# Three of four convolution taps of the RG-LRU as float32 products with diagonal matrices on TensorE

## The edit

In windows 0 to 10, TensorE multiplies three shifted views of the projected x by diagonal 128 by 128 matrices of the tap weights, float32, summing in one PSUM bank per ct; VectorE adds the bank to the first tap in one operation. GpSimd builds the diagonals of a slot (12 of them) in iterations -3, 1 and 5. The banks are those of the gates' matmuls, so each side now waits for the other. Projections and convolutions alternate in TensorE's program; the norm's matmuls, the next block's first two projections and the next gates stand behind all of them.

```diff
+        DG = arena[:, xro_o:xro_o + 3 * 12 * 128].rearrange("p (k c t o) -> p k c t o", k=3, c=4, t=3)
...
+        def on_pe(w):
+            return 0 <= w < NS - 1
... GpSimd, ahead of the load of x for block i + 4
+                if i in (-3, 1, 5):
+                    s = (i + 3) // 4
+                    pool.wait_ge(ident.s, ident.at("f32"))
+                    pool.wait_ge(wx.s, wx.at("all"))
+                    pool.wait_ge(wx2.s, wx2.at("all"))
+                    for ct in range(4):
+                        for tp in range(3):
+                            cwo = PPL["cw"][0] + (s * 4 + ct) * 4 + tp
+                            ins = pool.tensor_scalar(out=DG[:, s, ct, tp, :], in0=IDF, scalar1=PP[:, cwo:cwo + 1], scalar2=None, op0=ALU.mult)
+                    ins.then_inc(dg.s, dg.tick(s))
... TensorE, gates(w, cts)
+                    if ct < 2 and on_pe(w):
+                        pe.wait_ge(conv.s, conv.at(w, 2 * ct + 1, 0))
... TensorE
+            def convolve(w, ct):
+                kw = wins[w][1]
+                if ct == 0:
+                    if w == W0[kw]:
+                        pe.wait_ge(dg.s, dg.at(kw))
+                    pe.wait_ge(halo.s, halo.at(w))
+                    pe.wait_ge(pj_out.s, pj_out.at(w, 3))
+                if w >= 1:
+                    pe.wait_ge(g_t.s, g_t.at(w - 1, 2 + ct // 2, 1))
+                for tp in range(3):
+                    ins = pe.matmul(ps[4 + ct], lhsT=DG[:, kw, ct, tp, :], rhs=tap_src(w, ct, tp), start=(tp == 0), stop=(tp == 2))
+                ins.then_inc(cv_mm.s, cv_mm.tick(w, ct))
...
-                    proj(i + 2, range(2, 6))
+                for ct in range(4):
+                    if 0 <= i + 2 < KB:
+                        proj(i + 2, [2 + ct])
+                    if on_pe(i + 1):
+                        convolve(i + 1, ct)
... VectorE, taps(w, ct)
+                if on_pe(w):
+                    dve.wait_ge(tap0.s, tap0.at(w, ct))
+                    dve.wait_ge(cv_mm.s, cv_mm.at(w, ct))
+                    dve.tensor_tensor(out=out, in0=out, in1=ps[4 + ct], op=ALU.add).then_inc(conv.s, conv.tick(w, ct, 0))
+                    return
```

More of the change, by code:

```diff
@@ L360, in _write @@
         rope, sine, rtab, kr_e, car, halo = (sig(n) for n in ("rope", "sine", "rtab", "kr_e", "car", "halo"))
-        conv, xcb, g_mm, g_t, g_e, g_s, g_i, g_b, scan, hf_out, lo_w, lo_sq, mixl, gelu, tap0 = (
-            sig(n) for n in ("conv", "xcb", "g_mm", "g_t", "g_e", "g_s", "g_i", "g_b", "scan", "hf_out", "lo_w", "lo_sq", "mixl", "gelu", "tap0"))
+        conv, xcb, g_mm, g_t, g_e, g_s, g_i, g_b, scan, hf_out, lo_w, lo_sq, mixl, gelu, tap0, dg, cv_mm = (
+            sig(n) for n in ("conv", "xcb", "g_mm", "g_t", "g_e", "g_s", "g_i", "g_b", "scan", "hf_out", "lo_w", "lo_sq", "mixl", "gelu", "tap0", "dg", "cv_mm"))
         b_init, wqa, kt_rope = (sig(n) for n in ("b_init", "wqa", "kt_rope"))
@@ L928, in pe_stage_a @@
                     gates(i, (2, 3))
-                if 0 <= i + 2 < KB:
-                    proj(i + 2, range(2, 6))
+                for ct in range(4):
[3 more added lines that the diff above has]
+                        convolve(i + 1, ct)
                 for u in norms(i):
```

## The program it belongs to

```python
proj = h @ w_in
xr = proj[..., :OFF_Y]
xf = depthwise_conv(xr, lru_conv_w[0], lru_conv_b[0], CONV_WIDTH - 1, 0)
xb = depthwise_conv(xr, lru_conv_w[1], lru_conv_b[1], 0, CONV_WIDTH - 1)
hf = rg_lru(xf, ...)   # two block-diagonal products, sigmoids, exp, sqrt, then a scan
hb = rg_lru(xb, ..., True)
# depthwise_conv: out[t] = b + sum over four taps of x[t + k] * w[k], per channel, float32
```

## Baseline

| | |
|---|---|
| median of 3 runs | 2678.91 us |
| the profiled execution | 2675.75 us |
| its span on the slowest core | 2673.8 us |
| PE busy over the span | 2121.4 us, 79% |
| VectorE (DVE) busy | 1720.8 us, 64% |
| ScalarE (ACT) busy | 1977.2 us, 74% |
| GpSimd (POOL) busy | 290.3 us, 11% |
| VectorE's taps (L1761), 264 operations | 192.8 us, 732 ns each |

### One profiled run, no edit

How to read it: one execution, slowest core, us unless ns; L and a number is a source line. 1 busy time by engine, 2 the same in 40 slices (tenths; PEclk the granted TensorE clock), 3 DMA queues, 4 the chain that set the end, 5 groups by cost and what they waited for, 6 DMA issues and landing times.

```text
span 2673.8 us, 40214 instructions; the slowest of 8 cores (2668.7 to 2673.8 us)
## 1 busy us (share of the span) xinstructions
PE 2121.4 (79%) x11271; PEld 922.2 (34%) x11482; DVE 1720.8 (64%) x2896; ACT 1977.2 (74%) x2455; POOL 290.3 (11%) x330
## 2 busy tenths in 40 slices
PE   4655656562179899999898999999967779999997
PEld 1222222220044333334343434333333334555542
DVE  3898889889745454535455454523355469899987
ACT  4877878688489898999898999988857655444431
POOL 1222323333200000000000000000000000100000
PEclk9877778785589999999999999999989889999999
DMA  8322232311210000000000000032010213233313
GB/s 154 46 38 40 32 36 32 49 19 26 39 17 1 1 1 1 1 1 1 1 2 1 1 1 1 1 65 102 2 24 1 24 27 46 25 43 45 40 17 126
DMA packets 91062, 75.68 MB, mean 28 GB/s; under 512 B 55394, under 2 KB 78050, under 8 KB 90852
## 3 DMA queue, kind: packets, MB, share of 16 engines
q0 software_dynamic: 81680, 46.54, 14.1%
q1 hardware_dynamic: 9172, 26.56, 3.1%
HBM read 111.24 MB, written 8.39 MB: 45 GB/s over the span
## 4 chain that ended last, share of the span: by engine, by line
PE 55%; DVE 22%; issue 13%; ACT 6%; DVEq 1%; DMA 1%; POOL 1%; SPq 0%; ACTq 0%; POOLq 0%
PE psum L1071 16%; PE psum L1083 15%; PE psum L1285 9%; DVE arena L1761 5%; PE psum L1297 4%; DVE arena L1877 3%; PE psum L908 3%; PE psum L1202 2%; ACT arena L1518 2%; DVE arena L2238 2%; PE psum L1158 1%; PE psum L923 1%; DMA arena<-posk 1%; PE psum L1130 1%; ACT arena L1541 1%
## 5 line engine op out<-in xcount | busy, mean ns | idle before, releaser
L1518 ACT ACTIVATE arena<-psum,arena 128x1024 bf16<-128x1024 f32 x1024 | 1062.7, 1112 | 104.5 <-PE psum L1071 99.9
L1071 PE MATMUL psum<-arena 128*128 128x512 bf16 x2005 | 604.4, 381 | 20.9 <-ACT arena L1518 6.8
L1083 PE MATMUL psum<-arena 128*128 128x512 bf16 x1969 | 595.6, 380 | 21.3 <-DVE arena L1993 15.0
L1648 ACT ACTIVATE arena<-psum,arena 128x410 f32<-128x410 f32 (+1 forms) x220 | 150.7, 692 | 263.2 <-PE psum L1285 230.6
L1285 PE MATMUL psum<-arena 128*128 128x412 bf16 (+1 forms) x1760 | 325.6, 340 | 5.3 <-DVE arena L2238 2.6
L2238 DVE SCALAR_TENSOR_TENSOR arena<-psum,arena 128x410 f32<-128x410 f32 (+1 forms) x440 | 273.6, 641 | 44.4 <-ACT arena L1648 19.3
L1071 PEld LDWEIGHTS psum<-arena 128*128 128x128 bf16 x2048 | 164.0, 96 | 352.0 <-issue 281.6
L908 PE MATMUL psum<-arena 128*128 128x512 bf16 (+1 forms) x989 | 253.3, 410 | 30.0 <-DVE arena L1726 15.7
L1083 PEld LDWEIGHTS psum<-arena 128*128 128x128 bf16 x2048 | 173.8, 97 | 194.6 <-issue 39.0
L1285 PEld LDWEIGHTS psum<-arena 128*128 128x128 bf16 x1760 | 171.9, 98 | 152.9 <-issue 15.9
L1761 DVE SCALAR_TENSOR_TENSOR arena<-arena 128x512 f32<-128x512 f32 (+2 forms) x264 | 192.8, 732 | 25.5 <-DVE arena L1739 3.9
(11 more groups left out here) (262 smaller groups left out, 2628.4 us busy)
## 6 DMA issues: line engine op xcount, KB each, us to landing
arena<-xt POOLq DMA_DIRECT2D x20, 1024.0 KB, 10.6
arena<-w_up POOLq DMA_DIRECT2D x44, 256.0 KB, 5.3
arena<-xo SPq DMA_DIRECT2D x16, 512.0 KB, 7.5
out<-arena SPq DMA_DIRECT2D x16, 512.0 KB, 6.4
arena<-w_down POOLq DMA_DIRECT2D x5, 1024.0 KB, 11.3
arena<-w_in SPq DMA_DIRECT2D x1, 3072.0 KB, 34.3
arena<-w_in SPq DMA_DIRECT2D x1, 2048.0 KB, 14.8
arena<-w_mem_kv POOLq DMA_DIRECT2D x1, 2048.0 KB, 17.6
```

What stands on the lines that cost most here:

```text
L1071: ins = pe.matmul(ps[2 * (i % 2) + half], lhsT=kt[:, t * 128:(t + 1) * 128], rhs=qt[:, q0 + 512 * half:q0 + 512 * (half + 1)], start=True, ...
L1083: ins = pe.matmul(ps[4 + half], lhsT=vv3[:, t, :], rhs=PT[i % 4][:, 512 * half:512 * (half + 1)], start=(t == 0), stop=(t == NKT - 1))
L1518: act.activation(out=PT[i % 4], in_=psum[:, b:b + 1024], func=AF.Exp, scale=RK[h % 2][:, i % NKT:i % NKT + 1]).then_inc(ex.s, ex.tick(i))
L1648: act.activation(out=c_[:, 0:n], in_=ps[(2 * it + s) % 5][:, 1:n + 1], func=AF.Identity, scale=PP[:, fwo + 3 * chn + 1:fwo + 3 * chn + 2], ...
```

## Expected

The prediction took a first-stage window's chain to be bound by TensorE's projections and convolutions after the change: 2.2 us more in eleven windows, 24 us, plus 2 us for diagonals, on 2679 gives 2705 us, between 2680 and 2738 us.

## Timing with the edit

Change in run time: +1.3%.

With the change the kernel takes 2713.75 us (median of 4 runs) where it took 2678.76 us: a ratio of 1.0127, 95% interval 1.0107 to 1.0146, some 34 us slower.

The account below looks back on a forecast made before the run.

Parts of the forecast that it names:

- The mechanism: In eleven first-stage windows TensorE's projections and products take the place of VectorE's taps on the chain, ending 2.2 us later.
- the first windows: Windows 0 and 1, counted among the eleven changed windows of the first stage at the same 2.2 us more each.
- The price of a product: On TensorE, each float32 product is two instructions at 0.43 us, 0.86 us together; three taps take about 2.6 us.
- the dearer case that the prediction named: On TensorE, if float32 weight loads are not hidden, windows lose up to 6 us and the time is 2745 us.
- The loss per window: In each of eleven first-stage windows VectorE is done near 222.9 us instead of 220.7 us: 2.2 us more.
- GpSimd's diagonals ahead of a load: At the kernel's start, building the diagonals on GpSimd ahead of a load of x adds some 2 us.
- The way out that the prediction named: Shorter TensorE idle before a window keeps the clock high; gates and third projection about 2.7 us faster per window, near 2677 us.

## Looking back

### Why the prediction was right

The prediction was 2705 us, slower by 26 us; measured were 2713.75 us, about 34 us slower, of which 30 us arose in the first stage and 4 us in attention. The mechanism held, and two terms, the first windows and attention, were sized too small.

- **Main cause: the float32 products stand on TensorE in series with the projections, at the place on the chain where VectorE's taps stood, and last longer.** In the windows of the first stage (512 tokens each) the chain after the change is TensorE's: a projection of 1.74 us and three products of 2.58 us for each group of 128 channels (ct), 4.32 us, where VectorE had needed 3.0 us for an evacuation and three taps. With products of the same number, in the same places, with the same waits, but in bfloat16, the kernel took 2656.99 us instead of 2713.75 us. So the length of the products, not the hand-over between engines or the shared banks, made it slower; with such short products, which leave out the lower halves of their factors, the change was a gain of 22 us.
- **The price of a product was right.** It was taken from another float32 matmul of the trace, 0.43 us per instruction and 0.86 us per product. Three took 2.58 us, weight loads included, so the dearer case that the prediction named, weight loads that are not hidden and 2745 us, did not come. A projection's bfloat16 matmul of the same size takes 1.74 / 8 = 0.22 us at the same clock, a quarter. The Trainium skill says the same of the passes: by its page FP8 and Floating Point Precision, section TensorE Precision Notes, true float32 takes four passes through the array; this case's trace agrees with 0.86 against 0.22 us.
- **The loss per window was right once the pipeline was full.** Expected were 2.2 us in each window; the starts of the scans on one core show 21.1 us in nine, 2.3 us each. With two products instead of three TensorE took 0.86 us less per ct, those nine windows lost only 0.3 us each (mean of the cores), and the time fell to 2693.15 us.
- **The first windows were mis-sized.** The sum gave windows 0 and 1 the same 2.2 us each and added 2 us for GpSimd's diagonals ahead of a load, 6.4 us in all. The diagonals took 7.0 us of GpSimd and delayed nothing on the chain: the first projection on it began at 46.05 us on core 5, at 46.91 us before, with the start set by the load of the positions. So that term was nothing. But the first scan came 9.0 us later (9.7 us on the mean of the cores), which is more than twice the 4.4 us of the two windows; that the 2 us reckoned wrongly filled part of the difference is luck. In the iteration that convolves window 0 there are no gates and no scan yet: the chain runs through all four groups of projection and products, then the norm's matmuls, two projections and the first gates, all on TensorE, where it ran over VectorE's taps before. GpSimd's first taps of window 1 began at 88.08 us there, 82.12 us before.
- **Attention was left out of the sum.** It takes 4 us longer on the mean of the cores, although its code is the same. The trace shows the granted clock at half at some boundaries between heads where it had been full: 24.3 us at the low level on the mean of the cores after, 14.5 us before. With bfloat16 products and with two products attention was as long (1174.6 and 1174.9 us on the mean, against 1170.2 us before) in one profiled execution each, so it does not hang on the length of the products. Why the change makes these drops more frequent stays open.
- **The way out that the prediction named did not open, and would not have sufficed.** It said that a clock that stayed high over TensorE's idle time ahead of a window would give back 2.7 us per window and end near 2677 us (2.7 us in eleven windows are 30 us, which gives 2675 us). The clock still fell in the wake of this gap: the third projection of the block, the first on the window's chain, took 3.39 us where the next took 1.74 us. With the gap filled by idle matmuls the clock stayed nearly full (0.98 on the mean of windows 1 to 9 on one core, where it had been 0.88) and the kernel took 2696.29 us, 1.6 us less per window. The two pairs of gate matmuls ahead of that projection gained little: the second waits for ScalarE and starts about 1.16 us after the first whether a pair takes 1.01 us or 0.59 us. On the clock the Trainium skill states, on its page TensorE: Matmul & The Clock Gate, section What's actually happening, that "the default state is throttled, and activity releases the throttle"; the trace agrees, with a granted clock of 0.50 in this projection and 1.00 in the next.

### What to carry to other kernels

Moving work off the engine that a chain runs through pays only if the engine that receives it reaches the same point sooner. Lay the receiver's whole program between the two hand-overs end to end, with its clock as granted there: 66 us of VectorE's busy time were saved, and the kernel lost 34 us. Reckon the windows in which the pipeline fills separately: here the first two lost 9.0 us, the nine after them 2.3 us each. And tell what a low clock costs from what a change costs: filling the idle time won 17.5 us, though the kernel before had paid for the low clock too.

### What was not expected of the hardware

The clock can fall later than the gap. After 3.6 us without a matmul, the gates at 219.13 us still ran at 0.59 us for two with a granted clock of 0.97, and only the projection from 220.9 us on ran at 0.50, while TensorE was busy. One window earlier, behind a gap of the same 3.6 us, the gates at 188.20 us were slow already, 1.01 us for two. So the first matmul behind a gap does not tell what the gap costs.
